# fp32 score products in place of split ones, in a hybrid attention block

## What was changed

The four transposed blocks are copied once as fp32 (`qkT`), and the score block of query block 1 becomes one fp32 matmul per map. The subtraction on VectorE and its semaphore are gone.

```diff
-        qk0T = sb("qk0T", [P, 2, P])
-        qkT_hi = sb("qkT_hi", [P, 3 * P], fp32r)
-        qkT_lo = sb("qkT_lo", [P, 3 * P], fp32r)
+        qkT = sb("qkT", [P, 4 * P])
...
                 parts = [slice(0, P)] if h < HEADS else [slice(0, QK), slice(QK, 2 * QK)]
                 for S, part in zip((B, C), parts):
-                    pe.matmul(S[:, 0:P], qk0T[part, 0, :], qk0T[part, 1, :], start=True, stop=True)
-                for n, (q, k) in enumerate(((qkT_hi, qkT_hi), (qkT_hi, qkT_lo), (qkT_lo, qkT_hi))):
-                    for S, part in zip((B, C), parts):
-                        mm = pe.matmul(S[:, P:3 * P], q[part, 0:P], k[part, P:3 * P], start=n == 0, stop=n == 2)
+                    pe.matmul(S[:, 0:P], qkT[part, 0:P], qkT[part, 2 * P:3 * P], start=True, stop=True)
+                for S, part in zip((B, C), parts):
+                    mm = pe.matmul(S[:, P:3 * P], qkT[part, P:2 * P], qkT[part, 2 * P:4 * P], start=True, stop=True)
                 mm.then_inc(scores_done, 1)
...
                 act.wait_ge(qkT_done, h + 1)
-                act.activation(qk0T[:], A[:].rearrange("p (i n) -> p i n", i=2)[:, :, 0:P], ACT.Copy)
-                act.activation(qkT_hi[:], A[:, P:4 * P], ACT.Copy).then_inc(qkT_hi_ready, 1)
+                act.activation(qkT[:], A[:], ACT.Copy).then_inc(qkT_ready, 1)
...
-            def head_qkT_lo(h):
-                dve.wait_ge(qkT_hi_ready, h + 1)
-                dve.tensor_tensor(qkT_lo[:], A[:, P:4 * P], qkT_hi[:].bitcast(fp32), ALU.subtract).then_inc(qkT_ready, 1)
...
-                    if b < N_HEADS:
-                        head_qkT_lo(b)
```

More of the change, by code:

```diff
@@ L233, in build @@
         rope_ready, bias_ready = sem("rope_ready"), sem("bias_ready")
-        qkT_done, qkT_hi_ready, qkT_ready = sem("qkT_done"), sem("qkT_hi_ready"), sem("qkT_ready")
+        qkT_done, qkT_ready = sem("qkT_done"), sem("qkT_ready")
         scores_done, max_ready, exp_done, probs_ready = sem("scores_done"), sem("max_ready"), sem("exp_done"), sem("probs_ready")
```

## What the kernel has to compute

```python
# SEQ = 256, BLOCK_Q = 128: block 0 has keys 0..127, block 1 has keys 0..255
def diff_attention(q, k, v, lam):            # 8 heads, 2 maps, d = 64
    ...
        s = jnp.einsum('bqhmd,bkhmd->bhmqk', q[:, q0:q1], k[:, :q1]).astype(jnp.float32) * scale
        s = jnp.where(causal_mask(q0, q1), s, -jnp.inf)
        p = jax.nn.softmax(s, axis=-1)
        a = p[:, :, 0] - lam * p[:, :, 1]
        outs.append(jnp.einsum('bhqk,bkhd->bqhd', a.astype(v.dtype), v[:, :q1]))
...
def forgetting_attention(q, k, v, log_f):    # 8 heads, d = 128
    ...
        s = jnp.einsum('bqhd,bkhd->bhqk', q[:, q0:q1], k[:, :q1]).astype(jnp.float32) * scale
        s = s + (c[:, :, q0:q1, None] - c[:, :, None, :q1])
        s = jnp.where(causal_mask(q0, q1), s, -jnp.inf)
        p = jax.nn.softmax(s, axis=-1)
```

## The kernel as it stood

| | before |
|---|---|
| median of 3 runs | 742.33 us (742.2 to 744.16) |
| the profiled execution | 743.98 us, span 742.2 us |
| PE busy | 730.4 us (98%) |
| DVE busy | 565.6 us (76%) |
| ACT busy | 437.8 us (59%) |
| POOL busy | 126.3 us (17%) |
| granted TensorE clock, mean | 0.996 |
| L682 ACT copy to `qk0T`, median of 16 | 386 ns |
| L683 ACT copy to `qkT_hi`, median of 16 | 502 ns |
| L986 DVE subtraction to `qkT_lo`, median of 16 | 552 ns |
| L612 ACT copy of a 128x512 bank, mean | 684 ns |

### Its profile

The page is one execution under the profiler, slowest core; times in us unless marked ns, Lnnn a source line. Parts: engine busy times, 40 slices in busy tenths (PEclk is TensorE's granted clock), DMA queues, the critical chain, the costliest instruction groups (busy, mean ns, idle before and its releaser), DMA issues.

```text
span 742.2 us, 9799 instructions
## 1 busy us (share of the span) xinstructions
PE 730.4 (98%) x3536; PEld 610.1 (82%) x3536; DVE 565.6 (76%) x745; ACT 437.8 (59%) x654; POOL 126.3 (17%) x153
## 2 busy tenths in 40 slices
PE   8999999999999999999999999999999999999996
PEld 6898888888888888888878878788888888888885
DVE  6765798879779788878978886989998757655552
ACT  6964667566656565665656666667667444444531
POOL 0000223103010203030615050704050000001110
PEclk9999999999999999999999999999999999999998
DMA  8668465876956686785576777576677656755532
GB/s 314 216 204 314 172 226 192 259 219 244 325 181 240 217 257 220 269 295 180 218 251 198 239 249 287 179 275 215 215 245 240 221 181 227 300 186 187 195 140 114
DMA packets 47374, 168.97 MB, mean 228 GB/s; under 512 B 5400, under 2 KB 5408, under 8 KB 46816
## 3 DMA queue, kind: packets, MB, share of 16 engines
q1 hardware_dynamic: 46064, 164.97, 65.0%
q10 hardware_dynamic: 1008, 1.84, 0.7%
q0 software_dynamic: 256, 1.54, 0.6%
HBM read 166.23 MB, written 2.11 MB: 227 GB/s over the span
## 4 chain that ended last, share of the span: by engine, by line
PE 85%; DVE 5%; POOL 4%; DMA 3%; issue 2%; ACT 2%; DVEq 0%; POOLq 0%; ACTq 0%
PE Z L337 26%; PE Z L339 25%; PE Z L338 25%; PE Z L496 3%; POOL rope_t L1222 3%; DVE w_lo L840 2%; DMA w_raw<-in_w_main 2%; PE A L439 1%; PE A L405 1%; ACT w_hi L607 1%; PE B L421 1%; POOL z_sb L1227 1%; PE B L418 1%; DVE gates L907 1%; DMA g_col<-in_g_cols 1%
## 5 line engine op out<-in xcount | busy, mean ns | idle before, releaser
L840 DVE TENSOR_TENSOR w_lo<-w_raw,w_hi 128x1024 fp32r<-128x1024 f32 (+1 forms) x240 | 290.2, 1215 | 109.5 <-ACT w_hi L607 106.7
L607 ACT ACTIVATE w_hi<-w_raw 128x1024 fp32r<-128x1024 f32 (+1 forms) x235 | 243.7, 1043 | 186.3 <-PE Z L339 156.8
L337 PE MATMUL Z<-w_hi,hT_hi 128*128 128x512 f32 (+2 forms) x720 | 274.5, 381 | 1.4 <-DVE w_lo L840 1.4
L339 PE MATMUL Z<-w_hi,hT_lo 128*128 128x512 f32 (+2 forms) x720 | 272.9, 379 | 0.0
L338 PE MATMUL Z<-w_lo,hT_hi 128*128 128x512 f32 (+2 forms) x720 | 272.8, 379 | 0.0
L337 PEld LDWEIGHTS Z<-w_hi,hT_hi 128*128 128x128 f32 x720 | 135.3, 188 | 28.0 <-issue 1.9
L339 PEld LDWEIGHTS Z<-w_hi,hT_lo 128*128 128x128 f32 x720 | 135.3, 188 | 25.5
L338 PEld LDWEIGHTS Z<-w_lo,hT_hi 128*128 128x128 f32 x720 | 135.4, 188 | 24.6
L337 PE MATMUL Z<-w_hi,sum_hi 128*128 128x512 f32 x256 | 101.2, 395 | 0.0
L339 PE MATMUL Z<-w_hi,sum_lo 128*128 128x512 f32 x256 | 100.0, 390 | 0.0
L338 PE MATMUL Z<-w_lo,sum_hi 128*128 128x512 f32 x256 | 99.7, 390 | 0.0
(11 more groups left out here) (183 smaller groups left out, 593.6 us busy)
## 6 DMA issues: line engine op xcount, KB each, us to landing
w_raw<-in_w_main SPq DMA_DIRECT2D x283, 512.0 KB, 4.2
x_sb<-in_w_main SPq DMA_DIRECT2D x16, 512.0 KB, 7.1
w_raw<-in_w_fl SPq DMA_DIRECT2D x8, 264.0 KB, 3.0
o_T<-in_x SPq DMA_DIRECT2D x1, 2048.0 KB, 8.1
x_sb<-in_xT ACTq DMA_DIRECT2D x4, 256.0 KB, 7.3
x_sb<-in_xT SPq DMA_DIRECT2D x4, 256.0 KB, 6.2
gates<-c_rows_dram POOLq DMA_DIRECT2D x1, 1024.0 KB, 7.5
z_sb<-in_g_final SPq DMA_DIRECT2D x1, 1024.0 KB, 10.1
```

The lines of the kernel that those rows point to most:

```text
L337: pe.matmul(acc, a_hi, b_hi, start=first, stop=False)
L339: return pe.matmul(acc, a_lo, b_hi, start=False, stop=last)
L607: act.activation(w_hi[:, t % RING, 0:cols_of(t)], weights(t), ACT.Copy).then_inc(hi_ready, 1)
L840: dve.tensor_tensor(w_lo[:, t % RING, 0:n], weights(t), w_hi[:, t % RING, 0:n].bitcast(fp32), ALU.subtract).then_inc(lo_ready, 1)
```

## Forecast, written ahead of the run

The prediction took TensorE to bound the kernel, busy for 98% of the span. 742.33 us + 1.6 us for its products - 0.2 us for shorter waits gave 743.7 us, 8 times in 10 between 742.2 and 745.3 us.

## Timing with the edit

About level: a run takes 0.2% more time than it did.

The kernel after the change takes 744.0 us (median of 22 runs, 742.92 to 746.03) against 742.24 us before it (22 runs, 741.53 to 744.4). The ratio is 1.002, with a 95% interval of 1.0013 to 1.0027. By the ratio that is 1.5 us slower, from 1.0 to 2.0 us (0.0013 and 0.0027 of 742.24), and within 0.3%; the two medians lie 1.8 us apart, inside that range.

The account below looks back on a forecast made before the run.

Parts of the forecast that it names:

- TensorE's stream is what counts: Whole kernel: TensorE, busy for 98% of the span, sets the time, so only the change to its own products counts.
- The price of an fp32 pass: Second score block: two fp32 passes at 0.23 us replace three fp32r at 0.12 us; 0.1 us per head, +1.6 us.
- Two maps of 64 rows cost like one: Differential heads: both maps' fp32 passes start 0.01 us apart on separate row halves, so 0.1 us per head holds.
- The prediction's way to a slower end: Differential heads: the maps' fp32 passes run one after the other, 0.56 us more in 8 heads, 747.6 us; slower overall 0.24.
- The relief elsewhere: VectorE's subtraction and ScalarE's copies: off the path; part of TensorE's 1.4 us of waits comes back, say 0.2 us.

## Review

### Why the prediction was right, and where a size was off

The prediction was 743.7 us with a range of 742.2 to 745.3 us, and most likely no change beyond 0.3%; measured were 744.0 us and a ratio of 1.002. That the sum came within 0.3 us is in part luck. It took +1.6 us for TensorE's products, which the timelines put at 1.2 us, and -0.2 us for relief elsewhere, which no run resolved.

**The main cause.** TensorE has no slack (busy for 98% of the span, 4.7 us of waits in all after the change), and one fp32 product of 256 columns costs it more than three fp32r products of the same shape. Issuing the fp32 product five times in each map instead of once added 26.6 us, 0.416 us per added product; issuing the three split products five times added 23.2 us, 0.363 us per added set. The timelines of these two runs give 0.43 and 0.36 us. The difference, 0.075 us by the timelines, is paid in each of 16 heads: 16 x 0.075 = 1.2 us, inside the measured 1.0 to 2.0 us. The traces of the two kernels with one product each show it directly: each of the 8 forgetting heads takes 0.07 to 0.08 us longer around its scores, and each of the 8 differential heads 0.08 us. By the times alone it is (0.416 - 0.363) x 16 = 0.8 us, with an uncertainty of some 0.4 us from the three ratios' intervals. What lies between 1.2 us and the measured 1.5 us (1.8 us by the medians) is not resolved by these runs.

**TensorE's stream is what counts: right.** The prediction counted only the change in TensorE's own products, as TensorE is busy for 98% of the span. With the fp32 product on TensorE and the old copies and subtraction put back on ScalarE and VectorE, the kernel took 743.98 us, as the changed one does. With the three split products on TensorE and the short work of after on the others, it took 742.32 us, as the kernel before does (742.46 us beside it). In their first head, from the last weight product ahead of the scores to the second one behind them, the first of the two has 1.11 us and the second 1.04 us, as the changed kernel and the kernel before have. The time follows TensorE's products.

**The price of an fp32 pass: right in direction, too high in size.** An fp32 matmul leaves two records, which the prediction counted as two passes. It took a pass over 256 columns to cost 0.23 us, what an fp32r matmul of 512 columns does, and so 0.1 us per head and +1.6 us in all. Its ground was that an fp32 record of 128 columns lasts as long as an fp32r record of 256 (275 and 278 ns). The passes came 0.22 us apart, and with ten in a row 0.43 us for two; the term is 0.075 us per head and +1.2 us. The durations were alike again (0.38 us for an fp32 pass of 256 columns, 0.39 us for an fp32r matmul of 512), but the steps from start to start were not (0.216 and 0.227 us). The times of the runs alone do not tell 1.6 from 1.2 us; the timelines do. The Trainium skill, "FP8 and Floating Point Precision", section "TensorE Precision Notes", says that true FP32 takes four passes through the array, one for each pairing of high and low halves. With each pass at the price of an fp32r product, an estimate would be 4/3 of the three split products, 4/3 x 0.36 = 0.48 us; the trace has two records per matmul and 0.43 us, and the measurement decides.

**Two maps of 64 rows cost like one: right.** The prediction's way to a slower end was that the two maps' fp32 passes would run one after the other, for 747.6 us. In the trace of after they start together (563.41 us for both, 563.63 us for the next two), and with five products per map the kernel took 770.6 us, where maps one after the other would have made it 786 us (four more products at 0.44 us in each of 24 maps). Four more products cost 1.73 us in a differential head and 1.73 us in a forgetting one. The Trainium skill, "TensorE: Matmul & The Clock Gate", section "Why this matters for your kernels", says that matmuls whose operands lie in distinct row groups of 32 partitions run concurrently, with starts at most 4 ns apart. Here the halves of 64 rows start 0.00 to 0.01 us apart, which agrees as far as the trace, printed to 0.01 us, can tell.

**The relief elsewhere: off the path, as predicted, and the 0.2 us given back was not seen.** The prediction let the shorter work of VectorE and ScalarE give back 0.2 us of TensorE's waits. The removed subtraction was 0.55 us per head on VectorE. ScalarE's single copy took 0.60 us, not the 0.68 us that was estimated, in place of 0.39 + 0.50 us. None of it moved the end by an amount that the runs resolve: with all of it put back beside the one fp32 product the kernel took 743.98 us, a ratio of 1.002 (1.001 to 1.0031). A relief of 0.2 us is too small for that interval and stays open. The profiled execution of the kernel before has a wait of 0.9 us on a weight's low half that the one of after has not; the kernel with the subtraction put back has not got it either, so the subtraction alone does not make it. In that execution the chain that ends in the wait (at 434.13 us) leads back, through the heads' work on ScalarE and VectorE, to weight tiles that VectorE waited for: 1.26, 0.74 and 1.05 us between 407 and 423 us, 3.05 us in all. In the same stretch it waited 1.71 us for them in the kernel after, and 1.84 us with the subtraction put back. That late tiles made the wait is likely by this chain, but no run tested it.

### What to carry to other kernels

Where TensorE is busy for 98% of the span and its waits add up to a few microseconds, price a change by TensorE's starts, old sequence against new, and count work taken from the other engines as nothing until a wait on them is found. Take the price of a matmul from the steps between starts and not from the duration of its record. One fp32 product in place of three split ones is a small loss at 256 columns (0.43 against 0.36 us here), for less code and 0.55 us less of VectorE's time per head. Whether it is a gain where VectorE or ScalarE sets the end was not tried. For a difference of 0.2%, multiply the disputed instruction instead of repeating the run: five copies in both kernels turned 1.5 us into 5.0 us.

### What was not expected of the hardware

An fp32 pass of 256 columns (0.216 us in a row of ten, from 1.73 us for eight) is cheaper than an fp32r matmul of 512 columns (0.227 us, the mean of eleven steps from 401.80 to 404.30 us in before), and than two fp32r matmuls of 256 columns (0.24 us), although the records of the first two have nearly the same duration (0.38 and 0.39 us).

ScalarE's copy of a 128x512 bank took 599 ns for q and k, while the copy of the same shape that scales each partition by a value from memory took 686 ns on average (ScalarE's line L609 of after).
